# Differential attention: one reduction for the maxima of both maps, one combining factor, and an earlier first score

**Profiler page.** The page is one execution under the profiler, slowest core; times in us unless marked ns, Lnnn a source line. Parts: engine busy times, 40 slices in busy tenths (PEclk is TensorE's granted clock), DMA queues, the critical chain, the costliest instruction groups (busy, mean ns, idle before and its releaser), DMA issues. The chain is left out here.

```text
span 2226.7 us, 29267 instructions
## 1 busy us (share of the span) xinstructions
PE 1960.8 (88%) x11525; PEld 1480.4 (66%) x11525; DVE 755.5 (34%) x1392; ACT 737.7 (33%) x1026; POOL 1009.4 (45%) x784
## 2 busy tenths in 40 slices
PE   7879878999689997999879797799999997987998
PEld 5556654444267774444468586489988997757997
DVE  3453241111343133111145755941145114443112
ACT  3322321000243231000134543644455444344442
POOL 6326400000345630000067184058898888506986
PEclk9978999999899998999979998999999999898999
DMA  7536657999857647999954153036565665304662
GB/s 257 186 123 205 240 187 312 409 409 409 305 211 253 236 170 284 409 409 409 384 173 152 35 183 95 20 101 186 188 191 161 184 187 191 112 8 125 188 189 95
DMA packets 294981, 477.04 MB, mean 214 GB/s; under 512 B 16762, under 2 KB 196972, under 8 KB 294732
## 3 DMA queue, kind: packets, MB, share of 16 engines
q1 hardware_dynamic: 288812, 459.82, 58.4%
q10 hardware_dynamic: 6048, 15.53, 2.0%
HBM read 474.15 MB, written 1.15 MB: 213 GB/s over the span
## 5 line engine op out<-in xcount | busy, mean ns | idle before, releaser
L627 POOL TENSOR_TENSOR w_lo<-raw,w_hi 128x512 fp32r<-128x512 f32 x780 | 1009.2, 1329 | 1200.9 <-ACT w_hi L1397 1200.9
L693 PE MATMUL PS<-at_hi,w_hi 128*128 128x256 f32 x1680 | 489.4, 291 | 22.3 <-DVE at_lo L1904 18.6
L1397 ACT ACTIVATE w_hi<-raw 128x2048 fp32r<-128x2048 f32 x195 | 371.7, 1909 | 346.8 <-PE PS L695 330.3
L694 PE MATMUL PS<-at_lo,w_hi 128*128 128x256 f32 x1680 | 482.1, 287 | 0.0
L695 PE MATMUL PS<-at_hi,w_lo 128*128 128x256 f32 x1680 | 481.9, 287 | 0.0
L693 PEld LDWEIGHTS PS<-at_hi,w_hi 128*128 128x128 f32 x1680 | 329.3, 196 | 37.0 <-DVE at_lo L1904 18.4
L694 PEld LDWEIGHTS PS<-at_lo,w_hi 128*128 128x128 f32 x1680 | 329.4, 196 | 3.7 <-issue 2.6
L695 PEld LDWEIGHTS PS<-at_hi,w_lo 128*128 128x128 f32 x1680 | 329.1, 196 | 0.0
L693 PE MATMUL PS<-w_hi,at_hi 128*128 128x512 f32 (+1 forms) x480 | 193.3, 403 | 30.4 <-POOL w_lo L627 13.0
L694 PE MATMUL PS<-w_lo,at_hi 128*128 128x512 f32 (+1 forms) x480 | 188.3, 392 | 0.0
L695 PE MATMUL PS<-w_hi,at_lo 128*128 128x512 f32 (+1 forms) x480 | 188.1, 392 | 0.0
(11 more groups left out here) (304 smaller groups left out, 2342.0 us busy)
## 6 DMA issues: line engine op xcount, KB each, us to landing
raw<-ffn_w_gu SPq DMA_DIRECT2D x132, 512.0 KB, 4.9
raw<-ada_w SPq DMA_DIRECT2D x64, 768.0 KB, 5.6
raw<-l_e_gate SPq DMA_DIRECT2D x80, 512.0 KB, 11.2
raw<-ffn_w_down SPq DMA_DIRECT2D x66, 512.0 KB, 4.0
raw<-l_e_up SPq DMA_DIRECT2D x64, 512.0 KB, 8.5
raw<-l_e_down SPq DMA_DIRECT2D x48, 512.0 KB, 13.8
raw<-diff_w_in SPq DMA_DIRECT2D x48, 512.0 KB, 4.6
H<-l_e_down SPq DMA_DIRECT2D x40, 512.0 KB, 12.8
```

The costliest lines, as they stand in the source:

```text
L627: ins = nc.gpsimd.tensor_tensor(w_lo[:, n % RING, part], raw[:, order_of(n) % RAW, part], w_hi[:, n % RING, part].bitcast(F32), ALU.subtract)
L693: pe.matmul(dst, s_hi, m_hi, start=first, stop=False)
L694: pe.matmul(dst, s_hi, m_lo, start=False, stop=False)
L1397: nc.scalar.activation(w_hi[:, n % RING, :], raw[:, s % RAW, :], ACT.Copy).then_inc(hi_done, 1)
```

**Old kernel.**

| | before |
|---|---|
| median of three runs | 2227.85 us (2225.56 to 2231.66) |
| profiled execution, its own time | 2228.53 us |
| profiled execution, span | 2226.7 us |
| TensorE busy | 1960.8 us (88%) |
| VectorE busy | 755.5 us (34%) |
| ScalarE busy | 737.7 us (33%) |
| context attention, 1226 to 1254 us: VectorE busy, TensorE busy, granted clock | 26.26 us of 28, 18.06 us, 1.00 |
| context attention's start, 1214 to 1226 us: granted clock | 0.57 |
| latent attention, 1398 to 1442 us: VectorE busy, TensorE busy, ScalarE busy, granted clock | 42.00 us of 44, 35.88 us, 29.52 us, 0.99 |
| latent attention's start, 1385 to 1398 us: granted clock | 0.64 |
| grouped attention, 1948 to 1990 us: VectorE busy, TensorE busy | 23.75 us of 42, 35.46 us |

**Reference program.**

```python
    def attend(qb, keys, vals):
        s = jnp.einsum('bhmtd,bhmsd->bhmts', pair(qb), keys).astype(f32) * DIFF_DH ** -0.5
        p = jax.nn.softmax(s, axis=-1)
        a = (p[:, :, 0] - lam * p[:, :, 1]).astype(vals.dtype)
        return jnp.einsum('bhts,bhse->bhte', a, vals)

    def finish(o):
        Bt, _, Lt, _ = o.shape
        o = rmsnorm(o, subln) * (1.0 - lambda_init)
        return o.transpose(0, 2, 1, 3).reshape(Bt, Lt, DIFF_HEADS * 2 * DIFF_DH) @ w_out
```

**Change tried.** In the differential attention one VectorE reduction covers the two neighbouring PSUM banks of both maps and writes two maxima, and one small instruction makes both offsets. For that the two banks must be 4, 5 or 6, 7; three places skip one bank of the rotation. The weight of map 2 is folded into one column (`sum0 / sum1 * lambda`), so map 1 is no longer scaled in the pipeline: its sums are kept and the attention's output is divided by them when it leaves PSUM, every fourth step. In three attentions TensorE no longer waits for all query tiles before the first score; a score still waits for its own bank, and the full wait stands ahead of step 2.

```diff
@@ -233,6 +233,8 @@
         mv = sb("mv", [P, NT, 2])
         ms = sb("ms", [P, 6])
         st = sb("st", [P, 8, 4])
+        head_sums = sb("head_sums", [P, 8])
+        head_weights = sb("head_weights", [P, 8])
         hs = sb("hs", [P, 3, 32])
         rt = sb("rt", [P, 12, NT, N_EXP])
         route = sb("route", [1, 1], I32)
@@ -792,6 +794,7 @@
                     src = TAB[:, j % 2 * 256 + j // 2 * P:j % 2 * 256 + j // 2 * P + P] if wide else PB[:, 0, j * P:(j + 1) * P]
                     ins = pe.transpose(bank[:, j * P:(j + 1) * P], src, ident[:, :])
                 ins.then_inc(wb_full, 1)
+                c.add("wb", 1 - wide)
 
             def gemm_late(groups):
 
@@ -866,10 +869,13 @@
                     to_at(last, wait=False)
                 dn(False, True)
 
-            def attention(n, s_groups, scores, n_chunks, pv, fill=None):
+            def attention(n, s_groups, scores, n_chunks, pv, fill=None, queries_last=False):
+
 
                 pe.wait_ge(y_freed, c.get("y"))
-                pe.wait_ge(wb_freed, c.get("wb"))
+                queries_done = c.get("wb")
+                if not queries_last:
+                    pe.wait_ge(wb_freed, queries_done)
 
                 def transposed(i):
                     c.add("p")
@@ -891,6 +897,8 @@
                         for g in range(s_groups):
                             bank = wb_wait()
                             scores(it, g, bank).then_inc(wb_full, 1)
+                    if queries_last and it == 2:
+                        pe.wait_ge(wb_freed, queries_done)
                     if 0 <= it - 2 < n:
                         transposed(it - 2)
                     if 0 <= it - 3 < n:
@@ -934,6 +942,7 @@
                 pe.wait_ge(mod_in, 32 * (layer + 1))
                 bank = wb_wait()
                 pe.transpose(bank[:, 0:96], mod_staged[layer], ident[0:96, 0:96]).then_inc(wb_full, 1)
+                c.add("wb", layer)
 
             def head_gains():
 
@@ -965,7 +974,7 @@
                                         V[:, kc, h * P:(h + 1) * P], start=kc == 0, stop=kc == nk // P - 1)
                     if h % 4 == 3:
                         ins.then_inc(o_full, 1)
-                attention(16, 2, scores, lambda i: nk // P, pv)
+                attention(16, 2, scores, lambda i: nk // P, pv, queries_last=True)
 
             def context_and_latents():
 
@@ -1372,7 +1381,7 @@
                                     start=kc == 0, stop=kc == 3)
                 if h % 2 == 1:
                     ins.then_inc(o_full, 1)
-            attention(16, 1, scores, lambda i: 4, pv)
+            attention(16, 1, scores, lambda i: 4, pv, queries_last=True)
             pe.wait_ge(y_freed, c.get("y"))
             gemm(2, by_rows=True)
             to_at(HL)
@@ -1699,6 +1708,7 @@
                 tiles(4)
                 to_at(shifts(0, 0, 0))
                 plain(1)
+                c.add("wb")
                 heads_t(4, 4, 0, False)
                 diff_attention(0)
                 c.add("y", 2)
@@ -2204,7 +2215,9 @@
                         (ready if cs else D1)(dve.tensor_copy(PB[:, 0, cs * 256:(cs + 1) * 256].rearrange("p (t m d) -> p t m d", t=NT, m=2),
                                                               src.unsqueeze(2).to_broadcast([P, NT, 2, 64])))
                 full()
-                freed(dve.tensor_copy(TAB[:, :], bank()))
+                ins = dve.tensor_copy(TAB[:, :], bank())
+                c.add("wb", 1 - wide)
+                ins.then_inc(wb_freed, 2 - wide)
                 dve.wait_ge(wb_freed, c.get("wb"))
 
             def cols_out(dst):
@@ -2256,8 +2269,25 @@
             def attention(n, s_groups, nk, kind, scale, o_at, o_evac):
                 t0 = c.get("t")
 
+                def both_maps(i):
+
+                    w = nk(i)
+                    full()
+                    first = wb_bank(c.get("wb"))
+                    bank()
+                    full()
+                    bank()
+                    pair = st[:, (2 * i) % 8:(2 * i) % 8 + 2, :]
+                    t, h = divmod(i, 8)
+                    D1(dve.tensor_reduce(pair[:, :, 3], PS[:, first:first + 2, 0:w], AXX, ALU.max))
+                    dve.scalar_tensor_tensor(pair[:, :, 0], pair[:, :, 3], -1.0, q_scale[:, t, 2 * h:2 * h + 2], ALU.mult, ALU.mult)\
+                        .then_inc(max_ready, 1)
+
                 def m(i):
                     w = nk(i)
+                    if kind == "diff":
+                        both_maps(i)
+                        return
                     for g in range(s_groups):
                         full()
                         b = bank()
@@ -2285,12 +2315,12 @@
                     if kind == "diff":
                         s0, s1 = st[:, (2 * i) % 8, :], st[:, (2 * i + 1) % 8, :]
                         p0, p1 = PB[:, 2 * (i % 2), 0:w], PB[:, 2 * (i % 2) + 1, 0:w]
-                        dve.reciprocal(s0[:, 3:4], s0[:, 1:2]).then_inc(wb_freed, 1)
                         dve.reciprocal(s1[:, 2:3], s1[:, 1:2]).then_inc(wb_freed, 1)
+                        dve.tensor_copy(head_sums[:, i % 8:i % 8 + 1], s0[:, 1:2]).then_inc(wb_freed, 1)
                         dve.wait_ge(wb_freed, c.get("wbn") + 2)
                         c.add("wbn", 2)
-                        D1(dve.tensor_scalar(p1, p1, s1[:, 2:3], lam[:, 2:3], ALU.mult, ALU.mult))
-                        dve.scalar_tensor_tensor(p0, p0, s0[:, 3:4], p1, ALU.mult, ALU.add).then_inc(p_ready, 1)
+                        D1(dve.tensor_scalar(s1[:, 2:3], s1[:, 2:3], s0[:, 1:2], lam[:, 2:3], ALU.mult, ALU.mult))
+                        dve.scalar_tensor_tensor(p0, p1, s1[:, 2:3], p0, ALU.mult, ALU.add).then_inc(p_ready, 1)
                         return
                     s = st[:, i % 8, :]
                     p = PB[:, i % 4, 0:w]
@@ -2360,7 +2390,9 @@
             def columns(layer):
 
                 full()
-                freed(dve.tensor_copy(modcol[:, layer, :], bank()[:, 0:96]))
+                ins = dve.tensor_copy(modcol[:, layer, :], bank()[:, 0:96])
+                c.add("wb", layer)
+                ins.then_inc(wb_freed, 1 + layer)
                 dve.wait_ge(wb_freed, c.get("wb"))
 
             def head_gains():
@@ -2400,7 +2432,11 @@
                     c.add("o")
                     dve.wait_ge(o_full, c.get("o"))
                     t, h = divmod(i, 8)
-                    y_done(dve.tensor_copy((HC, HL)[path][:, t, (h // 4) * 512:(h // 4 + 1) * 512], ybank(c.get("y"), 0)))
+                    own = slice(h - 3, h + 1)
+                    D1(dve.reciprocal(head_weights[:, own], head_sums[:, own]))
+                    y_done(dve.tensor_tensor((HC, HL)[path][:, t, (h // 4) * 512:(h // 4 + 1) * 512].rearrange("p (h d) -> p h d", h=4),
+                                             ybank(c.get("y"), 0).rearrange("p (h d) -> p h d", h=4),
+                                             head_weights[:, own].unsqueeze(2).to_broadcast([P, 4, P]), ALU.mult))
                 attention(16, 2, lambda i: nk, "diff", None, lambda i: i % 4 == 3, o_evac)
                 dve.wait_ge(y_freed, c.get("y"))
                 for t in range(NT):
...
```

**Forecast.** VectorE was taken to set the pace, with TensorE waiting for it in each step of the latent and context attention. Savings of 6 + 5 + 2 - 0.5 = 12.5 us gave 2215 us, range 2209 to 2222.

**Effect.** About level: a run takes 0.37% less time than it did.

The changed kernel takes 2221.63 us (median of 12 runs, 2215.81 to 2225.38), the kernel before 2229.35 us beside it (12 runs): a ratio of 0.9963, 95% interval 0.9951 to 0.9975. It is faster by 7.7 us.

The account below looks back on a forecast made before the run.

Parts of the forecast that it names:

- The forecast of the steps: Latent and context attention: steps fall from 3.20 to 2.8 us and from 2.26 to 1.95 us, saving 6 and 5 us.
- bank set free, scores of both maps, reduction, offsets, next release: Latent step: scores 1.19, reduction 1.22, offsets and next release about 0.4, together 2.8 us; it sets the new step.
- The reciprocal at the output: Division at the attention output: about 0.25 us eight times, mostly hidden by VectorE's slack, 0.5 us lost.
- VectorE's own work in a latent step: Latent attention: VectorE's work per step falls from 3.20 to about 2.4 us.
- VectorE's saving: Latent step: not used whole, because the one reduction must wait for both maps; about 0.37 us saved per step.
- the gain of the early first scores: Starts of latent and grouped attention: VectorE's wait of 1.12 us goes, about as much in the grouped one, 2 us.
- The forecast's slower case: Clock stays low through these attentions: the loop through both maps takes 3.8 us against 3.20, time 2237 us; slower: chance 0.03.

**Why the prediction was right, and where a step of it failed.**

**The main cause of the measured 7.7 us is the one reduction over both maps.** With each map's maximum taken by itself again, and all else of the change kept, the kernel took 2230.4 us against 2229.8 us before it (ratio 1.0002, 0.9992 to 1.0013). It shortens VectorE's chain, which set the pace: two reductions of 0.68 us with an offset each become one of 1.23 us with one offset. A step is one head and 128 queries, 16 of them in each attention. A step of the attention for the latents (a latent step) took 3.20 us before, 3.07 with the rest of the change alone and 2.83 with the reduction added; one of the attention for the context 2.26, 2.11 and 1.87 us. In the stretches of this change (from the start of the context attention to the end of the latent one, and from the grouped attention to the end of the program, read from one trace of each kernel) the reduction is worth 8.1 us: 10.5 us from the context attention to the end of the latent one, less 2.4 us in the stretch from the grouped attention on, which it does not touch and where its steps are the same and the clock differs. The parts do not add up: with the reduction kept and only the factor undone the kernel was still 3.6 us faster than before (ratio 0.9982, 0.9969 to 0.9994), and its steps took 2.88 and 1.90 us.

**The forecast of the steps was right**, and with it the direction; the time of 2221.6 us lies in the range of 2209 to 2222 us, at its edge, 6.6 us above the 2215 us called likeliest. Of these 1.5 us are the kernel before, which took 2229.4 us beside it and not the 2227.9 us that the forecast started from; the rest is a gain of 7.7 us where 12.5 was forecast. It had 2.8 us for a latent step, from the loop "bank set free, scores of both maps, reduction, offsets, next release", and 2.83 us was measured; the sign that this loop is the limit is VectorE's wait of 0.19 us for TensorE in a step. For a context step it had 1.95 us and 1.87 was measured; the loop is the limit there too, as the reduction starts 0.10 us after the scores end, and what it counted as 0.5 us for offsets and release took 0.43. The context attention came out 5.5 us shorter, where 5 us was forecast. The reciprocal at the output, forecast as 0.5 us lost, cost less: a latent step with it takes 0.66 us more than one without, and with the plain copy before it took 0.73 us more; in the context attention it is 0.82 against 0.73 us, about 0.3 us over the attention. VectorE's own work in a latent step, forecast to fall to 2.4 us, fell to 2.83 less 0.27 of waiting, 2.6 us; nothing in the sum hung on it. The forecast also expected that the loop would not let VectorE's saving be used whole. With the factor undone alone a latent step took 2.88 us: of the factor's saving of 0.3 us in VectorE's work 0.05 us counts there.

**The factor is worth more than its instructions in the context attention.** With both maps scaled in the pipeline again this attention was 0.7 us longer, but the stretch behind it 2.4 us longer, because the attention then ended at the lower clock. The forecast had no term for this; in the changed kernel it is 1.7 us won behind the context attention. It takes the reduction as well: with two reductions and the factor kept the attention also ended at the lower clock, and the stretch behind it took 129.1 us as before. Why the clock holds when both are there is not shown.

**The step that failed is the gain of the early first scores.** The forecast read VectorE's wait of 1.12 us ahead of the first maximum as 1.1 us won in the latent attention and as much in the grouped one, 2 us in all. The wait did go: the first maximum came 1.1 us earlier. Nothing was won. Put into the kernel before alone, the early scores gave a ratio of 1.0010 (0.9997 to 1.0024); with the changed kernel waiting for all query tiles again it took 2218.2 us, 11.6 us less than before, and the stretches of this change were 2.7 us shorter. By the intervals of the two times alone (0.9935 to 0.9960 against 0.9951 to 0.9975) the two kernels are not apart; it is the stretches that show it, repeated in a second trace of the changed kernel to 0.25 us. So +2 us was forecast for this part and about -2.7 us came.

**Against the forecast, stretch by stretch:** the context attention gained 5.5 us (5 forecast), what lies behind it 1.7 (nothing forecast), the latent attention 3.8 (6 from its steps and 1 from its start), and from the grouped attention to the end 2.2 us were lost (1 gained in the forecast). That makes 8.7 us, against 12.5. It was luck that the 1.7 us made up for a part of the misses; without them the time would be about 2223 us, outside the range. The latent attention falls short even without the early scores, by 4.2 us instead of 6: the forecast gave each of the 16 steps its saving at full clock. In the changed kernel the scores of the fifth step started 14.3 us behind VectorE's write of the last query tile, only 0.2 us earlier than before: 11 us behind that write the lower clock still lasted (0.50), where it had ended in the kernel before (1.00). From the fifth to the last scores 4.2 us were saved, 0.38 us a step.

**What took it back is TensorE's clock.** It was at its lower level in the first steps of the latent attention before and in the changed kernel, with and without the early scores, and two steps of the changed kernel took 3.78 and 4.69 us there. With the early scores TensorE idles for 3.35 us in this stretch, without them for 1.80, and of the 1.1 us won at the first maximum 0.6 us is left at the fifth step; in the grouped attention 0.35 us is left at the last maximum. More than that is lost at the ends. In the changed kernel the latent and the grouped attention ended at the lower level (0.72 and 0.76 over those stretches), without the early scores both ended at full clock (1.00), and eight products with V of the grouped attention took 3.68 us instead of 2.00. Filling TensorE's idle time with products that nobody reads kept the clock at 1.00 through the whole latent attention and made it 3.9 us shorter, 7.7 us shorter than before, about the 7 us forecast for it. The Trainium skill says in "TensorE: Matmul & The Clock Gate", section "Loop structure matters more than you think", that the loop nest decides whether matmuls stay at full clock: dense work keeps it, a long wait for a DMA between matmuls loses it. The trace of the kernel with the filled waits agrees, though the waits here are for VectorE; in the context attention, told below, the clock fell ahead of the wait.

**What stays open** is why an attention ends at the lower clock. For the grouped one five traces of kernels with early scores show it, one with them does not (each map's maximum by itself), and the two traces without early scores do not; its steps at full clock are the same in all. The latent one ends at the lower clock in three of the six traces with early scores and in neither without. That the early scores themselves bring it about is argued from these counts and not shown; apart from the changed kernel each kernel has one trace. The forecast's slower case, the lower clock throughout both attentions, did not come; parts of it did, and its price of 3.8 us for a latent step at the lower clock was met (3.78).

**What to carry to other kernels.**

Count a pipelined step as a loop from a buffer's release to its next release, through every engine, and not as the sum of one engine's work: merging two reductions paid, while the scaling that ran beside the scores was worth 0.05 us a step or less by its own instructions. A wait ahead of the first use of a result is only worth its length if the engine that is brought forward has work behind it; if it then idles, look at the granted clock of the next steps before counting the gain. In a stage with gaps of some microseconds on TensorE, try to keep it at work there: four products without use were worth 3.9 us in an attention of 58 us. Compare that with not making the gap at all: simply waiting for all query tiles again gave 2218.2 us for the whole kernel, the filled waits 2218.9 us, and the two are not apart.

**What the runs showed of the hardware that was not expected.**

- The clock can fall without a long wait. In the changed kernel's context attention TensorE went from the projections through 16 products of 2 columns (1.90 us) into 8 products of scores (2.20 us) with hardly a gap, and the clock fell while the scores ran (1.00 from 1216 to 1218 us, 0.58 in the stretch below), ahead of the wait of 2.62 us that follows them:

```profile
1218.00:1220.00 2.00, 1.59 (x6) 0.61 (x3) 1.89 (x4) 1.61 (x3) 1.77 (x2) 0.58 0.88 329
```

- Two traces of one program had the same stretches to 0.15 us while the time ahead of them differed by 1.7 us. The slow ends of the latent and of the grouped attention were at the same places; at the start of the latent one the clock fell 3.2 us earlier in one trace than in the other, and the attention was no longer for it (57.9 against 57.8 us).
- The scores of two maps, each on its own 64 rows of TensorE, took 1.17 us as a pair, about what one product of 128 rows and 512 columns took (1.13 us for the single one added between the early scores). The Trainium skill says in "TensorE: Matmul & The Clock Gate", section "Why this matters for your kernels", that products on distinct groups of rows run at the same time; the trace agrees. That is likely why waiting for both maps costs the one reduction so little; no run put the maps one behind the other.
- One VectorE reduction may span two neighbouring PSUM banks and costs 1.23 us for 1024 elements per partition, against 0.68 us for 512: 0.13 us less than two.
